# Neighbourhood attention: own turned rows copied right behind the exponentials, scores issued two steps ahead

### What does this kernel compute?

```python
def neighbourhood_attention(h, hc, wqkv, wo, rpb, need_ctx):
    ...
    def row_block(args):
        r, q_row = args
        rs = jnp.clip(r - kh // 2, 0, rows - kh)
        k_win = lax.dynamic_slice_in_dim(kg, rs, kh, axis=1).reshape(B, kh * GRID_W, H, dh)
        v_win = lax.dynamic_slice_in_dim(vg, rs, kh, axis=1).reshape(B, kh * GRID_W, H, dh)
        dy_idx = rs + jnp.arange(kh, dtype=jnp.int32) - r + (NA_KH_MAX - 1)
        bias = rpb32[:, dy_idx[None, :, None], dx_idx[:, None, :]].reshape(H, GRID_W, kh * GRID_W)
        bias = jnp.concatenate([bias, ctx_bias], axis=-1)
        o = _mha(q_row, jnp.concatenate([k_win, kc], axis=1), jnp.concatenate([v_win, vc], axis=1),
                 mask, bias)
        return o.reshape(B, GRID_W, H * dh)
    ...

def _mha(q, k, v, mask=None, bias=None):
    s = jnp.einsum('bqhd,bkhd->bhqk', q, k).astype(jnp.float32) * (q.shape[-1] ** -0.5)
    if bias is not None:
        s = s + bias
    if mask is not None:
        s = jnp.where(mask, s, NEG_INF)
    p = jax.nn.softmax(s, axis=-1).astype(v.dtype)
    return jnp.einsum('bhqk,bkhd->bqhd', p, v)
```

### Which lines change?

TensorE's transposes are cut in two, one part for each head, and the first waits only for the first head's exponential, by a new semaphore `first_exp`. TensorE's order for step g becomes transposes(g), scores(g+2), values(g). ScalarE's becomes exponentials(g), copies of the turned rows of g, copy of the values of g-1. The wait of the exponentials on the transposes of two steps before is dropped, as ScalarE's own order now covers it. VectorE's order, all operations, their shapes and all buffers stay.

```diff
--- before.py
+++ after.py
@@ -1764,8 +1764,8 @@
         S = K.ps(ctx, "scores", [P, 2, 2, 512])
         R = K.ps(ctx, "turned", [P, 2, 512])
         V = K.ps(ctx, "valued", [P, 2, 512])
-        s_ready, biased, m_ready, e_done, w_ready, x_ready, x_out, o_done = (
-            K.sem("nat_" + n) for n in ("scores", "biased", "max", "exp", "weights", "values", "values_out", "done"))
+        s_ready, biased, m_ready, first_exp, e_done, w_ready, x_ready, x_out, o_done = (
+            K.sem("nat_" + n) for n in ("scores", "biased", "max", "first_exp", "exp", "weights", "values", "values_out", "done"))
         turned = [K.sem("nat_turned") for _ in range(2)]
         turned_out = [K.sem("nat_turned_out") for _ in range(2)]
         bias_full = [K.sem("nat_bias") for _ in range(2)]
@@ -1796,14 +1796,13 @@
                                                 k[mine, hh, first:first + size], start=True, stop=True)
                 last.then_inc(s_ready, 1)
 
-            def turn(g):
-                pe.wait_ge(e_done, g + 1)
-                for j in range(2):
-                    if g >= 1:
-                        pe.wait_ge(turned_out[j], g)
-                    for c in range(ALL // P):
-                        last = nc.tensor.transpose(R[:, j, c * P:(c + 1) * P], prob[:, g % 2, j, c * P:(c + 1) * P], ident)
-                    last.then_inc(turned[j], 1)
+            def turn(g, j):
+                pe.wait_ge(e_done if j else first_exp, g + 1)
+                if g >= 1:
+                    pe.wait_ge(turned_out[j], g)
+                for c in range(ALL // P):
+                    last = nc.tensor.transpose(R[:, j, c * P:(c + 1) * P], prob[:, g % 2, j, c * P:(c + 1) * P], ident)
+                last.then_inc(turned[j], 1)
 
             def values(g):
                 hh, qt = divmod(g, NTX)
@@ -1824,12 +1823,11 @@
             for g in range(2):
                 scores(g)
             for g in range(STEPS):
-                if g >= 1:
-                    if g + 1 < STEPS:
-                        scores(g + 1)
-                    values(g - 1)
-                turn(g)
-            values(STEPS - 1)
+                for j in range(2):
+                    turn(g, j)
+                if g + 2 < STEPS:
+                    scores(g + 2)
+                values(g)
 
         @block.vector
         def _(dve):
@@ -1889,11 +1887,12 @@
                 b = g % 2
                 act.wait_ge(m_ready, g + 1)
                 if g >= 2:
-                    act.wait_ge(turned[1], g - 1)
                     act.wait_ge(w_ready, g - 1)
                 for j in range(2):
-                    nc.scalar.activation(prob[:, b, j, :], S[:, b, j, :], ACT.Exp, bias=nm[:, b, j:j + 1], scale=scale,
-                                         accum_out=rs[:, b, j:j + 1])
+                    done = nc.scalar.activation(prob[:, b, j, :], S[:, b, j, :], ACT.Exp, bias=nm[:, b, j:j + 1], scale=scale,
+                                                accum_out=rs[:, b, j:j + 1])
+                    if j == 0:
+                        done.then_inc(first_exp, 1)
                 act.drain()
                 act.sem_inc(e_done, 1)
 
@@ -1908,10 +1907,8 @@
                     act.wait_ge(o_done, g - 1)
                 nc.scalar.copy(both_parts[:, g % 2, :], V[:, g % 2, 0:2 * P]).then_inc(x_out, 1)
 
-            exps(0)
             for g in range(STEPS):
-                if g + 1 < STEPS:
-                    exps(g + 1)
+                exps(g)
                 take(g)
                 if g >= 1:
                     take_values(g - 1)
```

### What does the profiler show before the change?

The page is one execution under the profiler, slowest core; times in us unless marked ns, Lnnn a source line. Parts: engine busy times, 40 slices in busy tenths (PEclk is TensorE's granted clock), DMA queues, the critical chain, the costliest instruction groups (busy, mean ns, idle before and its releaser), DMA issues. The chain is left out here.

```text
span 3421.4 us, 46247 instructions
## 1 busy us (share of the span) xinstructions
PE 3222.2 (94%) x18428; PEld 2647.8 (77%) x18428; DVE 2225.3 (65%) x2970; ACT 1435.4 (42%) x1933; POOL 350.7 (10%) x225
## 2 busy tenths in 40 slices
PE   7998999999999998899999999899889989999996
PEld 5887767888888796678887778879677766777774
DVE  6467846656666425758776555556755358888885
ACT  5216733212222215633233433333433147777775
POOL 0020000000000000000000024501200022222221
PEclk9999999999999999999999999999999999999998
DMA  6550012353442221145654239011023259999993
GB/s 250 192 179 13 1 50 87 124 178 128 166 138 90 68 86 41 40 143 191 221 175 133 74 104 293 5 50 51 12 62 93 68 222 383 379 376 372 377 362 121
DMA packets 371664, 521.54 MB, mean 152 GB/s; under 512 B 19619, under 2 KB 313123, under 8 KB 345873
## 3 DMA queue, kind: packets, MB, share of 16 engines
q1 hardware_dynamic: 362112, 502.22, 42.5%
q0 software_dynamic: 9360, 16.72, 1.4%
HBM read 483.43 MB, written 51.90 MB: 156 GB/s over the span
## 5 line engine op out<-in xcount | busy, mean ns | idle before, releaser
L313 DVE TENSOR_TENSOR lo<-exp_raw,exp_hi 128x2048 fp32r<-128x2048 f32 x192 | 438.9, 2289 | 63.8 <-ACT exp_hi L3736 63.8
L3736 ACT CAST exp_hi<-exp_raw 128x2048 fp32r<-128x2048 f32 x192 | 366.7, 1914 | 110.3 <-PE exp_down_acc L302 49.3
L301 PE MATMUL ffn_acc<-lo,up_w_hi 128*128 128x512 f32 x1140 | 407.7, 358 | 0.0
L300 PE MATMUL ffn_acc<-normed_hi,up_w_hi 128*128 128x512 f32 x1008 | 360.3, 357 | 11.4 <-DVE lo L313 11.4
L481 DVE SCALAR_TENSOR_TENSOR aside_w<-aside_w,aside_c 128x1024 f32<-128x1024 f32 x176 | 211.8, 1227 | 81.0 <-DMA aside_w<-in_ada_t 73.8
L301 PEld LDWEIGHTS ffn_acc<-lo,up_w_hi 128*128 128x128 f32 x1140 | 216.1, 190 | 30.0
L300 PEld LDWEIGHTS ffn_acc<-normed_hi,up_w_hi 128*128 128x128 f32 x1008 | 191.4, 190 | 42.0 <-DVE lo L313 13.0
L1461 ACT ACTIVATE conv<-ffn_acc,vecs 128x768 f32<-128x768 f32 (+1 forms) x88 | 73.1, 881 | 301.2 <-PE ffn_acc L302 301.2
L302 PE MATMUL ffn_acc<-normed_hi,lo 128*128 128x512 f32 (+1 forms) x528 | 188.3, 357 | 0.0
L302 PE MATMUL ffn_acc<-gated_hi,lo 128*128 128x512 f32 (+1 forms) x528 | 186.7, 354 | 0.0
L302 PE MATMUL ffn_acc<-normed_hi,up_w_lo 128*128 128x512 f32 x480 | 169.7, 354 | 0.0
(11 more groups left out here) (673 smaller groups left out, 8679.4 us busy)
## 6 DMA issues: line engine op xcount, KB each, us to landing
exp_raw<-in_w_experts SPq DMA_DIRECT2D x192, 1024.0 KB, 8.0
aside_w<-in_ada_t SPq DMA_DIRECT2D x176, 512.0 KB, 6.3
up_w<-in_ffn_up SPq DMA_DIRECT2D x88, 512.0 KB, 4.8
x_rows<-dn_zero SPq DMA_DIRECT2D x42, 384.0 KB, 5.1
y_rows<-dn_zero SPq DMA_DIRECT2D x42, 384.0 KB, 5.1
ada_w<-in_ada_first SPq DMA_DIRECT2D x8, 1024.0 KB, 12.9
v<-in_ada_t SPq DMA_DIRECT2D x16, 512.0 KB, 6.6
gate_w<-in_w_in SPq DMA_DIRECT2D x16, 512.0 KB, 4.6
```

The source lines that it names most:

```text
L300: nc.tensor.matmul(out, left[0], right[0], start=start, stop=False)
L301: nc.tensor.matmul(out, left[0], right[1], start=False, stop=False)
L313: return engine.tensor_tensor(lo, value, hi.bitcast(F32), ALU.subtract)
L3736: nc.scalar.copy(hi[slot(e, j)][:], raw[tile(e, j)][:]).then_inc(tile_hi[j], 1)
```

### What were the times without the change?

| what | value |
|---|---|
| median of three runs | 3431.03 us |
| profiled execution, its own time / its span | 3423.58 / 3421.4 us |
| mean granted clock of TensorE | 0.982 |
| busy over the span: PE, DVE, ACT, POOL | 94%, 65%, 42%, 10% |
| window 1310 to 1345 us: PE, DVE, ACT busy; PE instructions; clock | 28.11, 26.35, 21.11 us; 244; 0.89 |
| window 1345 to 1380 us | 30.82, 25.30, 22.53 us; 302; 0.99 |
| window 1380 to 1415 us | 30.73, 26.78, 23.09 us; 307; 1.00 |
| 1304 to 1442 us: ACT prob L1895 waits for DVE nm L1856 | 47.9 us, 31 times |
| the same stretch: DVE scores L1851 waits for PE scores L1795 | 26.8 us, 22 times |
| the same stretch: PE valued L1820 waits for ACT pT L1903 | 15.9 us, 26 times |
| copy of the weights, L1865, and bias, L1840, at 1331 to 1336 us, beside GpSimd | 2.35 and 3.12 us |
| the same two at 1339 us | 0.23 and 0.95 us |

### What was predicted before the run?

A two-step loop through the maxima bounded the kernel before, TensorE's own work after, at 3.75 us a step. Savings of 10 us (23 steps) and 3 us (eight early ones) made 13 us: 3418 us expected, between 3411 and 3426.

### What happened to the run time?

The edit saved 0.72% of the run time.

The kernel after the change takes 3406.31 us, median of four runs (3402.38 to 3413.28), against 3431.21 us (median of four, 3430.73 to 3432.28) before. The ratio is 0.9928 with a 95% interval of 0.9908 to 0.9949: 24.9 us faster, with an interval of 17.5 to 31.6 us (3431.21 times one less the bounds).

The account below looks back on a forecast made before the run.

Parts of the forecast that it names:

- the loop: Neighbourhood attention before the change: scores, maxima, exponentials, copies of turned rows, values, transposes, next scores, closing over two steps.
- two of its terms: Attention savings: 23 undisturbed steps at 0.45 us each, 10 us; eight early steps, 3 us in all.
- What bounded the kernel before: Attention steps before: no single engine, but a two-step loop through the maxima, sets the step, near 4.2 us undisturbed.
- What breaks the loop: Attention: scores get nearly two steps for their maxima, and copies no longer sit behind the next step's exponentials.
- The new floor: Attention after: TensorE's own scores, weights, values and transposes, 3.78 us with a middle tile; estimated 3.75 us undisturbed.
- the later steps: The 23 undisturbed attention steps: 0.45 us gained in each, 10 us.
- The mean step before: Attention before the change: 138.4 us for 31 intervals, 4.46 us each.
- The early steps: Eight early attention steps: they keep the slow clock and GpSimd's interference, and gain 3 us in all.
- The way to the other side: Attention: exponentials no longer overlap same-step transposes, hand-overs add 1 us to ScalarE's 3.56; step 4.6 us, end 3436 us.
- The rest of the program: Stages after the attention: they should simply shift.

### Why was the prediction wrong: the loop was right, two of its terms were too small?

**The cause of the gain.** Before the change ScalarE made the exponentials of the next step ahead of copying the turned rows of this one. So the copies, and with them the values and TensorE's next transposes, stood behind the next step's maxima on VectorE. That closed a loop over two steps: scores, maxima, exponentials, copies, values, transposes, 8.3 to 8.4 us a pair, 4.17 us a step. With ScalarE's order changed, and no split of the transposes, the kernel took 3408.47 us against 3430.36, and its undisturbed steps 3.61 us, as with the whole change. That order is the main cause of the 24.9 us measured (3431.21 to 3406.31). The second part of the diff, transposes that start behind the first of the two exponentials, did nothing for an undisturbed step: alone it left the step at 4.17 us, and taken out of the kernel after it cost 0.5 us over the whole attention (116.6 against 116.1), nearly all of it in the last step.

**What bounded the kernel before: right.** The prediction said that no engine but a loop through the maxima sets the step. With each reduction cut from 1.23 to 0.69 us the kernel before lost 0.53 us per pair of steps; the same cut in the kernel after left its usual steps at 3.53 and 3.65 us.

**What breaks the loop: half right.** It said that the scores, issued further ahead, get nearly two steps for their maxima, and that the copies leave their place behind the next exponentials. Only the second is true. TensorE's order is the same before and after; the diff wrote one sequence in two ways. Written out for three steps (transposes 0, scores 2, values 0, transposes 1, scores 3, ...), the two listings agree. The maxima did get more time, but because ScalarE now asks for them behind its copies, and not because the scores come earlier.

**The new floor: right in kind, too high by 0.16 us.** TensorE's own work was said to bound the step after, at 3.75 us; it does, at 3.59 (two steps of 3.53, two of 3.65). The sum took the transposes at 1.09 us and the weights at 0.49, their times in the profile. But a matmul group's time in the profile runs over the start of the next. From start to start, which is what adds up, they take 1.02 and 0.42 us. This also sized the later steps too low: 10 us said, 13.2 measured (91.73 to 78.55 for 22 steps). The mean step before was given as 4.46 us, with the last step's own transposes counted in; from step to step it is 4.43 (137.22 in 31). Nothing rests on that.

**The early steps: 3 us said for eight of them, 8.8 measured for nine. This is the larger miss.** The prediction let the slow clock and GpSimd's interference stay. Even so, eight steps at the 0.56 us that each quiet step gained would be 4.5 us. Beyond that, GpSimd's work cost the old order 5.5 us and the new one 1.5 (worked out below), and behind it the clock fell only in the old one. In the kernel before, GpSimd's 4.67 us of work fell on VectorE's copy of the weights and on the bias (timeline of VectorE; 0.23 and 0.95 us when alone), and the next step's bias addition and maxima stood behind them:

```profile
1330.96 2.35 DVE L1865 COPY weights<-rr 128x128 f32<-128x128 f32 x1
1333.23 3.12 DVE L1840 SCALAR_TENSOR_TENSOR bias<-bias,consts 128x768 f32<-128x768 f32 x1
1336.42 0.38 DVE L1872 TENSOR_TENSOR o<-both_parts 128x128 f32<-128x128 f32 x1
1336.65 0.74 DVE L1851 TENSOR_TENSOR scores<-scores,bias 128x512 f32<-128x512 f32 x1
```

ScalarE then waited for the maxima (timeline of ScalarE), and TensorE with it:

```profile
1338.98 0.69 ACT L1895 ACTIVATE prob<-scores,nm 128x512 f32<-128x512 f32 x1 [4.46 <-DVE nm L1856]
```

That step took 7.62 us. And TensorE's clock, 1.00 in the window of the wait, fell behind it (windows; the last three figures are clock, DMA share, GB/s):

```profile
1335.00:1340.00 5.00, 3.03 (x28) 2.08 (x23) 4.69 (x8) 1.01 (x3) 0.53 (x1) 1.00 0.30 87
1340.00:1345.00 5.00, 3.25 (x26) 2.62 (x26) 3.19 (x8) 3.81 (x10) 0.00 (x0) 0.74 0.18 73
1345.00:1350.00 5.00, 5.00 (x51) 4.11 (x50) 2.71 (x6) 1.89 (x5) 0.00 (x0) 0.92 0.00 0
```

In the kernel after, the same work of GpSimd again made VectorE's copy of the weights long, and the scaling that ends the maxima too. But the maxima have time to spare, so of this TensorE met only the late weights, and the clock stayed at 1.00 from 1325 to 1350 us (timeline of VectorE, then of TensorE):

```profile
1327.22 1.23 DVE L1852 TENSOR_REDUCE mx<-scores 128x2 f32<-128x1024 f32 x1
1328.53 1.02 DVE L1854 TENSOR_SCALAR nm<-mx 128x2 f32<-128x2 f32 x1
1329.47 0.15 DVE L1861 RECIPROCAL rr<-rs 128x2 f32<-128x2 f32 x1
1329.69 2.23 DVE L1863 COPY weights<-rr 128x128 f32<-128x128 f32 x1
```

```profile
1332.07 0.46 PE L1813 MATMUL valued<-consts,weights 128*128 128x128 f32 x2 [0.89 <-DVE weights L1863]
```

With GpSimd's work moved to a later step, steps 0 to 8 took 40.18 us in the old order (45.49 with it there) and 36.46 in the new (36.65). Step 0 has to be left out of this comparison, as it differed with the clock at its start: 5.87 and, with the work moved, 6.04 us in the old order, 5.15 and 6.48 in the new. Steps 1 to 8 gained 8.1 us (39.62 to 31.50). Of these, 4.2 are there without GpSimd (34.14 to 29.98), and 4.0 because its work cost the old order 5.5 us and the new one 1.5.

Part of those 4.0 us is luck: in the kernel after, the bias (0.95 us) just missed GpSimd's work. Moved to a later step in the old order, the work missed the bias too. There it lengthened the scaling and the copy by 3.0 us, nearly the 2.9 of the kernel after, and two steps by 2.9 us in all. By these two runs the order is worth about 1.4 us of the 4.0 (2.9 less 1.5) and the place of the work about 2.6, an estimate. Nor does the new order absorb everything. Moved to a later step there, the work lengthened the copy of the weights alone, by 1.89 us (2.12 instead of 0.23), and steps 9 to 30 by 1.85. TensorE needs the weights at once; only the maxima have time to spare.

**The way to the other side did not come.** ScalarE's new loop with its hand-overs was feared at 4.6 us a step. It is far shorter, but only just shorter than TensorE's work. In the kernel after, TensorE starts the transposes 0.14 us behind the end of the last exponential's sum in a step of 3.53 us, and 0.26 us behind it in one of 3.65. That leaves about 3.4 us and a hand-over for ScalarE's loop, an estimate. The 0.83 to 0.95 us that ScalarE waits for TensorE in these steps are mostly the transposes themselves. So a cut of TensorE's work alone would, by this estimate, gain little before ScalarE bounds the step; no run tested it.

**The rest of the program: shifted, as said.** The attention's stretch gave 22.3 us; the whole time 24.9, whose interval of 17.5 to 31.6 us holds it. The 2.6 us between them are not explained further: the experts' part varies by about 6 us between executions of kernels that do not differ there.

### What carries over to other kernels?

When no engine is full, write down each engine's instruction stream over two or three steps before costing a diff, and look for the loop: the next step's work ahead of this step's hand-over on an in-order engine puts that work's whole chain of producers into this step. Size a TensorE-bound floor from start to start of the groups, not from their times, and test a supposed loop by shortening one member and seeing if the whole cut comes through. A disturbance on a side engine is paid for where it falls on work that the loop or the bounding engine needs at once, and absorbed where it falls on work with slack. Here the old order paid 5.5 and 2.9 us for GpSimd's work at its two places and the new one 1.5 and 1.85, so the steps next to a disturbance can gain more than the quiet ones.

### What did the hardware show?

GpSimd's two subtractions take 2.36 us each (mean of the two). While they ran, some of VectorE's instructions grew: the copy of 128x128 from 0.23 to 2.35 us, the bias of 128x768 from 0.95 to 3.12, and even a scaling of 128x2 from 0.17 to 1.02 and 1.16. The reduction of the scores, which reads PSUM, kept its 1.23 us beside them (in the kernel after from 1327.22 us, with GpSimd at work from 1327.17). The excess of the copy and of the bias, 2.12 and 2.17 us, is nearly one of GpSimd's instructions.

The Trainium skill, page "SBUF — State Buffer", section "SBUF: two separate sides", says that GpSimd and a VectorE instruction in a two-port mode, or one with two inputs in SBUF beside a GpSimd instruction that reads SBUF, contend for one pair of ports under an exclusive lock: whichever starts first holds it for the whole instruction, and the other is fully blocked. By that rule a VectorE instruction loses up to the rest of a GpSimd one; the excess of 2.12 and 2.17 us under instructions of 2.36 agrees, and so does the reduction that kept its time. Which mode the copy and the scaling ran in no run here shows.

TensorE's clock at the start of the attention differed between kernels that do the same there. From 1310 to 1315 us it was 0.50, its lower level of 1.2 GHz, in the kernel before and in the kernel after with GpSimd's work moved, behind 5 us in which TensorE had been busy for 2.75 and 1.89 us; in the kernel after it was 0.85, behind the same 1.89 us, and in the kernel before with the split alone 1.00, behind 1.86 us. Step 0 took from 3.88 to 6.48 us in the eight kernels profiled, so the first steps are not a measure of any of these edits.
